# The stage of the last 48 rows as six jobs, with scores and values in column parts of the PE array

**Profiler page.** One profiled execution on the slowest core, in us unless ns is written; L12 is line 12 of the kernel. 1 busy time (PEld: TensorE's weight loads), 2 busy tenths in 40 slices (PEclk: granted clock), 3 DMA queues, 4 the chain that ended last, 5 costly groups with the idle time before them and its releaser, 6 DMA issues. The chain is left out here.

```text
span 1497.0 us, 20384 instructions
## 1 busy us (share of the span) xinstructions
PE 1280.3 (86%) x7382; PEld 934.7 (62%) x7382; DVE 670.8 (45%) x1145; ACT 516.0 (34%) x1008; POOL 195.3 (13%) x325
## 2 busy tenths in 40 slices
PE   5999999995999889887897959993799999999910
PEld 5999999994555555555555648872465555555510
DVE  4432044311666533563535244537355544554436
ACT  4321221111455533554121233210245454454412
POOL 1011200122200000000000012110122222122115
PEclk9999999997899955998999979995899999999965
DMA  5212211214100000001603362116699998999436
GB/s 174 91 43 92 79 48 61 69 56 152 37 1 1 1 15 7 15 8 44 224 0 113 127 181 105 61 43 258 236 333 317 324 330 313 328 318 325 161 151 221
DMA packets 75847, 204.46 MB, mean 137 GB/s; under 512 B 13385, under 2 KB 34121, under 8 KB 67328
## 3 DMA queue, kind: packets, MB, share of 16 engines
q1 hardware_dynamic: 60112, 168.38, 32.6%
q0 software_dynamic: 15664, 35.09, 6.4%
HBM read 183.90 MB, written 37.09 MB: 148 GB/s over the span
## 5 line engine op out<-in xcount | busy, mean ns | idle before, releaser
L554 PE MATMUL psP<-w_hi,xn_hi 128*128 128x256 f32 (+1 forms) x864 | 249.5, 289 | 3.1 <-DVE xn_lo L443 2.0
L554 PE MATMUL psP<-w_hi,xn_lo 128*128 128x256 f32 (+1 forms) x864 | 243.9, 282 | 0.0
L554 PE MATMUL psP<-w_lo,xn_hi 128*128 128x256 f32 (+1 forms) x864 | 243.6, 282 | 0.0
L2116 PE MATMUL psG<-w_gu,xgT 128*128 (+1 forms) x528 | 239.0, 596 | 2.3 <-DMA w_gu<-in_w_gate 1.2
L2116 PEld LDWEIGHTS psG<-w_gu,xgT 128*128 128x128 f32 x528 | 98.2, 191 | 101.4 <-issue 96.1
L554 PEld LDWEIGHTS psP<-w_hi,xn_hi 128*128 128x128 f32 (+1 forms) x864 | 158.2, 183 | 4.1 <-DVE xn_lo L443 2.4
L554 PEld LDWEIGHTS psP<-w_hi,xn_lo 128*128 128x128 f32 (+1 forms) x864 | 158.9, 184 | 0.0
L554 PEld LDWEIGHTS psP<-w_lo,xn_hi 128*128 128x128 f32 (+1 forms) x864 | 158.1, 183 | 0.0
L354 ACT ACTIVATE nat<-psP 128x256 f32<-128x256 f32 (+1 forms) x104 | 39.8, 383 | 234.1 <-PE psP L554 234.1
L2218 DVE TENSOR_TENSOR down_lo<-w_dn,down_hi 128x1024 fp32r<-128x1024 f32 x66 | 77.9, 1221 | 83.3 <-ACT down_hi L2160 83.3
L791 DVE TENSOR_TENSOR_SCAN E<-E,edge 128x257 f32<-128x257 f32 (+7 forms) x32 | 84.0, 2624 | 0.5 <-ACT E L759 0.5
(11 more groups left out here) (306 smaller groups left out, 2228.6 us busy)
## 6 DMA issues: line engine op xcount, KB each, us to landing
w_gu<-in_w_gate SPq DMA_DIRECT2D x33, 1024.0 KB, 6.9
w_gu<-in_w_up SPq DMA_DIRECT2D x33, 1024.0 KB, 7.4
w_dn<-in_w_down SPq DMA_DIRECT2D x33, 1024.0 KB, 7.6
w<-in_w_in SPq DMA_DIRECT2D x18, 512.0 KB, 3.5
y<-expert_rows SPq DMA_DIRECT2D x16, 512.0 KB, 5.8
Kc<-in_cache_sb_k SPq DMA_DIRECT2D x4, 1024.0 KB, 5.4
Vc<-in_cache_sb_v SPq DMA_DIRECT2D x8, 512.0 KB, 3.6
Kc<-in_cache_diff_k SPq DMA_DIRECT2D x4, 1024.0 KB, 8.5
```

The costliest lines, as they stand in the source:

```text
L554: last = nc.tensor.matmul(psP[0:m, u % NPS, 0:BW], x[:, c, tok], y[b % 2][:, c, :], start=first, stop=final)
L2116: last = nc.tensor.matmul(psG[:, :].rearrange("p (o g f) -> p o g f", o=1, g=2), xgT[:, c, :], gu5[:, ds(slot, 1), :, c, :], start=(c == 0 ...
```

**Timings so far.**

| what | us |
|---|---|
| median of 3 runs | 1495.56 (1489.22 to 1497.45) |
| profiled execution, its own time | 1498.82 |
| its span in the trace | 1497.0 |
| PE busy, whole span | 1280.3 (86%) |
| DVE busy, whole span | 670.8 (45%) |
| ACT busy, whole span | 516.0 (34%) |

**Task.**

```python
def stick_breaking_block(q, k, v, q_pos, k_pos):          # 8 heads of 64
    z = jnp.einsum('bqhd,bkhd->bhqk', q, k, preferred_element_type=jnp.float32) * (SB_DIM ** -0.5)
    visible = (k_pos[None, :] < q_pos[:, None])[None, None]
    log_keep = jnp.where(visible, -jax.nn.softplus(z), 0.0)
    between = lax.cumsum(log_keep, axis=3, reverse=True) - log_keep
    w = jnp.where(visible, jnp.exp(jax.nn.log_sigmoid(z) + between), 0.0)
    return jnp.einsum('bhqk,bkhd->bqhd', w, v.astype(jnp.float32))

def diff_attn_block(q, k, v, q_chunk, k_chunk, lam, subln_g, lam_init):   # 4 heads, two maps each, values of 128
    s = jnp.einsum('bqhd,bkhd->bhqk', q, k, preferred_element_type=jnp.float32) * (DF_DIM ** -0.5)
    visible = (k_chunk[None, :] <= q_chunk[:, None])[None, None]
    p = jax.nn.softmax(jnp.where(visible, s, -jnp.inf), axis=-1)
    B, _, Q, K = p.shape
    p = p.reshape(B, DF_HEADS, 2, Q, K)
    a = p[:, :, 0] - lam * p[:, :, 1]
    o = jnp.einsum('bhqk,bkhe->bqhe', a, v.astype(jnp.float32))
    return rms_norm(o, subln_g) * (1.0 - lam_init)
```

**Patch.** The tail has one job for sb and one for df: with 16 rows a head, two heads fill 32 columns, and its four pairs of heads lie in the four quarters of the partitions. The sample rows keep two jobs for sb and two for df. The query matrix of a pair is 32 columns wide for the tail and 64 for the sample rows; each pair's scores are one matmul that writes to its own quarter or half of the partitions. Values are one matmul for each 32 columns of weights, with 64 or 128 value columns, written to the quarter of that head or pair. The copies of transposed keys and weights are split between ScalarE and VectorE; the df scores are copied out of PSUM by VectorE in an instruction that also keeps the running minimum of their negative, in place of ScalarE's copy and a row maximum. Buffers: three banks for transposes (two before), four weight tiles (three), four value tiles (two). The order of TensorE's work is changed, and the results are stored in ten transfers in place of one. Three constants and two small VectorE instructions are added early in the kernel. The core of the diff:

```diff
                     for i in range(2):
                         p = 2 * (b % 2) + i
                         for half in range(2):
-                            c = 32 * (2 * (p % 2) + half)
+                            c = (hi - lo) * half
                             r = slice(64 * half, 64 * half + 64)
                             last = nc.vector.tensor_copy(g[f"qs_{group}_{who}"][r, p, c:c + hi - lo], ps[r, i, lo:hi])
...
-    jobs = [(who, grp, gi) for who in ("tail", "samp") for grp in ("sb", "df") for gi in range(2)]
+    jobs = [("tail", "sb", 0), ("tail", "df", 0), ("samp", "sb", 0), ("samp", "sb", 1), ("samp", "df", 0),
+            ("samp", "df", 1)]
...
+    NKT = PAST // P
+    NZ, NT_, NW, NV = 3, 3, 4, 4
...
+    def stick(j):
+        return jobs[j][1] == "sb"
+
+    def width(j):
+
+        return 64 if jobs[j][:2] == ("samp", "df") else P
+
+    units = [("k", "sb", n) for n in range(NKT // 2)]
+    units += [("w", 0, n) for n in range(len(groups(0)))]
+    units += [("k", "sb", n) for n in range(NKT // 2, NKT)]
+    units += [("w", 1, n) for n in range(len(groups(1)))]
+    units += [("k", "df", n) for n in range(NKT)]
+    units += [("w", j, n) for j in range(2, NJ) for n in range(len(groups(j)))]
+    unit_of = {x: u for u, x in enumerate(units)}
+    wgroup_of = {x: n for n, x in enumerate([x for x in units if x[0] == "w"])}
+
+    def by_scalar(x):
+
+        if x[0] == "k":
+            return x[1] == "sb" and x[2] < NKT // 2 or x[2] % 2 == 0
+        return x[1] in (1, 2, 3) or x[1] == 5 and x[2] % 2 == 1
...
-    Vc = [sb(st, f"Vc{i}", [P, 4, 256]) for i in range(2)]
+    Vc = [sb(st, f"Vc{i}", [P, 4, 256]) for i in range(NV)]
     zs = [sb(st, f"zs{i}", [P, NK]) for i in range(2)]
-    wT = [sb(st, f"wTs{i}", [P, 4, P]) for i in range(3)]
+    wT = [sb(st, f"wT8{i}", [P, 4, P]) for i in range(NW)]
     mix8 = sb(st, "mix8", [LAST, D])
-    nm = sb(st, "nms", [P, len(d_of)])
+    tmix = sb(st, "tmix", [P, P])
+    nm = sb(st, "nms", [P, 5, len(d_of)])
...
-        load_v(vloads[0])
-        load_v(vloads[1])
+        for x in vloads[:NV]:
+            load_v(x)
         sp.dma_start(g["w_out"][:, :, :], A["w_out"][0].rearrange("(c p) n -> p c n", p=P)[:, :, 0:512]) \
             .then_inc(g["w_out_in"], 16)
-        load_k(("df", 0))
-        load_k(("df", 1))
-        load_k(("df", 2))
-        load_k(("df", 3))
-        for x in vloads[2:]:
+        for n in range(NKT // 4):
+            load_k(("df", n))
+        for x in vloads[NV:]:
             load_v(x)
+        top = FULL * P
         sp.wait_ge(o_kept, NJ)
-        sp.dma_start(g["mixd"][FULL * P:NTOK, :], mix8[:, :]).then_inc(mix_stored, 16)
-        sp.wait_ge(mix_stored, 16)
+        sp.dma_start(g["mixd"][top:top + NS, 0:512], mix8[0:NS, 0:512]).then_inc(mix_stored, 16)
+        sp.dma_start(g["mixd"][top:NTOK, 512:D], mix8[:, 512:D]).then_inc(mix_stored, 16)
+        for p in range(HP):
+            for half in range(2):
+                c = P * p + 64 * half
+                sp.dma_start(g["mixd"][top + NS:NTOK, c:c + 64],
+                             tmix[32 * p + 16 * half:32 * p + 16 * half + TAIL, 64 * half:64 * half + 64]) \
+                    .then_inc(mix_stored, 16)
+        sp.wait_ge(mix_stored, 160)
...
         def scores(j):
             who, grp, gi = jobs[j]
             q = g[f"qs_{grp}_{who}"]
+            pairs, m = (range(HP), 32) if who == "tail" else (range(2 * gi, 2 * gi + 2), 64)
             for n, (a, b) in enumerate(chunks(j)):
                 c = chunk_of[(j, n)]
-                if c >= 3:
-                    pe.wait_ge(z_kept, c - 2)
+                if c >= NZ:
+                    before = chunk_list[c - NZ]
+                    if stick(before[0]):
+                        pe.wait_ge(sz_kept, sz_count[before])
+                    else:
+                        pe.wait_ge(dz_kept, dz_count[before])
                 own = b - a < 512
                 if who == "samp" and n == 0:
-                    pe.wait_ge(T_kept, use_of[("k", grp, NKT - 1)] + 1)
-                for pp in range(2):
+                    kept(("k", grp, NKT - 1))
+                    kept(("k", grp, NKT - 2))
+                masked = own and grp == "sb"
+                for x, p in enumerate(pairs):
                     if who == "tail":
-                        k = g["kT_" + grp][:, 2 * gi + pp, a:b]
+                        k = g["kT_" + grp][:, p, a:b]
                     else:
-                        k = g["kTnew_" + grp][:, 2 * gi + pp, :] if own else kTc[:, 2 * gi + pp, a:b]
-                    masked = own and grp == "sb"
-                    last = nc.tensor.matmul(psZ[:, c % 3, 0:b - a], q[:, 2 * gi + pp, :], k,
-                                            start=(pp == 0), stop=(pp == 1 and not masked))
+                        k = g["kTnew_" + grp][:, p, :] if own else kTc[:, p, a:b]
+                    last = nc.tensor.matmul(psZ[m * x:m * x + m, c % NZ, 0:b - a], q[:, p, :], k,
+                                            start=True, stop=not masked)
                 if masked:
-                    last = nc.tensor.matmul(psZ[:, c % 3, 0:b - a], g["ident"], g["new_mask"][:, 0:b - a],
-                                            start=False, stop=True)
+                    mask = g["tail_mask"] if who == "tail" else g["new_mask"]
+                    last = nc.tensor.matmul(psZ[:, c % NZ, 0:b - a], g["ident"], mask, start=False, stop=True)
                 last.then_inc(qk_full, 1)
...
         def values(j, n):
             who, grp, gi = jobs[j]
             gr = groups(j)
-            u = use_of[("w", j, n)]
-            M = P if grp == "sb" else 64
-            pe.wait_ge(T_kept, u + 1)
+            w = wgroup_of[("w", j, n)]
+            kept(("w", j, n))
             if n == 0 and j >= 2:
                 pe.wait_ge(o_kept, j - 1)
             if (j, n) in vload_of:
                 v = vload_of[(j, n)]
-                pe.wait_ge(v_in[v % 2], 16 * (v // 2 + 1))
-            f = slice(256 * gi, 256 * gi + 256)
+                pe.wait_ge(v_in[v % NV], 16 * (v // NV + 1))
+            heads = width(j) // 32
+            N = 64 if who == "samp" and grp == "sb" else P
             for x, (a, m) in enumerate(gr[n]):
-                if who == "tail":
-                    val = g["v_" + grp][:, a // P, f] if m == P else g["vtail_" + grp][0:m, f]
-                else:
-                    val = Vc[v % 2][:, x, :] if m == P else g["vnew_" + grp][0:m, f]
-                last = nc.tensor.matmul(psO[0:M, j % 2, 0:256], wT[wgroup_of[("w", j, n)] % 3][0:m, x, 0:M], val,
-                                        start=(n == 0 and x == 0), stop=(n == len(gr) - 1 and x == len(gr[n]) - 1))
+                for s in range(heads):
+                    if who == "tail":
+                        f = slice(P * s, P * s + P)
+                        val = g["v_" + grp][:, a // P, f] if m == P else g["vtail_" + grp][0:m, f]
+                    elif m == P:
+                        val = Vc[v % NV][:, x, N * s:N * s + N]
+                    else:
+                        val = g["vnew_" + grp][0:m, 256 * gi + N * s:256 * gi + N * s + N]
+                    last = nc.tensor.matmul(psO[32 * s:32 * s + 32, j % 2, 0:N], wT[w % NW][0:m, x, 32 * s:32 * s + 32],
+                                            val, start=(n == 0 and x == 0),
+                                            stop=(n == len(gr) - 1 and x == len(gr[n]) - 1))
             last.then_inc(pv_done, 1)
 
+        def weigh(j):
+            n_g = len(groups(j))
+            transposes(j, 0)
+            for n in range(1, n_g):
+                transposes(j, n)
+                values(j, n - 1)
+            values(j, n_g - 1)
+
         scores(0)
-        cache_keys("sb")
         scores(1)
-        for k in range(NJ):
-            n_g = len(groups(k))
-            transposes(k, 0)
-            for n in range(1, n_g):
-                transposes(k, n)
-                values(k, n - 1)
-            values(k, n_g - 1)
-            if k + 2 < NJ:
-                scores(k + 2)
-            if k + 2 == 5:
-                cache_keys("df")
+        cache_keys("sb", range(NKT // 2))
+        weigh(0)
+        cache_keys("sb", range(NKT // 2, NKT))
+        scores(2)
+        weigh(1)
+        scores(3)
+        cache_keys("df", range(NKT))
+        weigh(2)
+        scores(4)
+        weigh(3)
+        scores(5)
+        weigh(4)
+        weigh(5)
+
+    def keep_keys_on(eng, copy, x):
+
+        u = unit_of[x]
+        eng.wait_ge(T_full, u + 1)
+        if x[1] == "df":
+            eng.wait_ge(qk_full, chunk_of[(3, len(chunks(3)) - 1)] + 1)
+        return copy(kTc[:, :, P * x[2]:P * x[2] + P], psT[:, u % NT_, :].rearrange("p (c k) -> p c k", c=HP))
+
...
+        def copy(out, ps):
+            return nc.scalar.activation(out, ps, ACT.Copy)
+
+        def keep_sticks(j):
+            for n, (a, b) in enumerate(chunks(j)):
+                c = chunk_of[(j, n)]
```

(223 more changed lines are left out.)

75 lines of the change are left out of this document (29 added, 46 removed).

**Outcome.** The edit saved 4.2% of the run time.

The changed kernel takes 1426.65 us (median of 4 runs, 1420.11 to 1436.78) against 1493.82 us for the kernel before on the same chip: a ratio of 0.9575, 95% interval 0.953 to 0.9621, or 67 us less by the medians. The profiled execution took 1429.9 us, its span is 1427.8 us.

A forecast was written before the change was run, and what follows sets the result against it. TensorE's work was taken to bound the stage: scores 22 us, values near 10 and folds about 3 cut about 35 us; gaps give 5, scans and stores return 3 to 5. Forecast 1458 us, range 1437 to 1482.

The forecast's parts named there:

- TensorE sets the pace of the stage: Around the stage TensorE is busy 144.3 of 170 us, VectorE 67.7, so the sum goes by TensorE's work.
- The condition that the other engines keep up: In the stage, counting only TensorE's work holds as long as the other engines keep up; no size of its own.
- Overlap of scores: Score matmuls in different column parts overlap imperfectly: sample scores from twice 14.3 to about 17 us, tail 16 to 6; 22 us.
- the price of a narrow value matmul: Values grow from 208 to 552 instructions at 65 to 85 ns: 36 to 47 us against about 53, gain near 10.
- a narrow instruction might cost 130 ns with no overlap: Rival: column parts don't overlap, values take 71 us, scores keep theirs, time about 1509 us; chance of slower 0.03.
- Gaps: Split copies and deeper buffers in the stage should take some 5 us of gaps.
- The fold and transpose term: Folding and transposing the tail in one job each saves about 3 us: 32 folds become 16, half the tail transposes go.
- The ten stores: Ten small stores, together with scans now less hidden, give back some 3 to 5 us.

**Why the prediction was wrong.**

The main cause of the measured 67 us: matmuls that write to different column parts of the array run at the same time, which cuts TensorE's busy time on scores and values in the stage from 101.6 us to 45.6. The second cause: the copies out of PSUM are shared by two engines, so that TensorE hardly waits for them (1.4 us in the stage for copies of weights, against 8.9 us before). The runs that show it (granted clock and busy time of TensorE in the stage; idle is the rest of the stage):

| kernel | time, us | stage, us | busy, us | idle, us | clock |
|---|---|---|---|---|---|
| before | 1493.82 | 160.0 | 140.2 | 19.8 | 0.96 |
| changed | 1426.65 | 93.0 | 82.1 | 10.9 | 0.86 |
| changed, all values written to one quarter | 1447.51 | 112.8 | 103.5 | 9.3 | 0.97 |
| the same, and sample scores full width | 1459.27 | 126.2 | 117.5 | 8.7 | 0.98 |
| changed, all copies on VectorE | 1443.66 | 106.4 | 81.1 | 25.3 | 0.86 |
| all copies on VectorE, values in one quarter, sample scores full width | 1483.41 | 151.6 | 126.6 | 25.0 | 0.90 |
| before, with the column parts alone | 1466.45 | 135.8 | 100.6 | 35.2 | 0.86 |
| changed, buffer counts of before | 1433.30 | 101.6 | 81.6 | 20.0 | 0.90 |

Undoing the column parts of the values and of the sample scores cost 33 us with the copies shared, and 40 us (45 by the stage) with the copies all on VectorE; it shows as busy time. Undoing the split of the copies cost 17 us (13 by the stage) with the column parts and 24 us (25 by the stage) without; it shows as idle time, and where the parts were undone also as 9.1 us of busy time on the same instructions at a lower granted clock. With both undone only 0.4% of gain was left.

Point by point:

- That TensorE sets the pace of the stage was right: it was busy for 140.2 of 160.0 us, and 58 of the 67 us are work taken from it. The condition that the other engines keep up was not safe, as the gaps below show.
- Overlap of scores was expected, 22 us worth. It was 26.5 us (48.6 to 22.1); the size was a little low. The sample scores halved (28.6 to 15.4 us for their 512-key instructions), the tail's fell to a third (16.3 to 5.2 us).
- **The step that failed is the price of a narrow value matmul.** The prediction took 65 to 85 ns for each of the 552, near a row of an earlier stage where two halves of the array alternate (86 ns apiece with 128 columns moving), so 36 to 47 us in all and a gain near 10 us. Measured were 23.5 us, 43 ns on the average, and a gain of 29.5 us: 19.5 of the 31 us by which the forecast of 1458 us was too high. The price of two parts had been carried over to instructions most of which, 416 of the 552, alternate between four, and 272 of which move only 64 columns. With 128 columns moving, an instruction costs 116 ns of busy time where all write to one quarter (7.4 us for 64), 66 ns where two quarters alternate (8.4 us for 128, in the run with all copies on VectorE), and 34 ns where four do (2.2 us for 64). With 64 columns it is 62 ns in one quarter (15.8 us for 256) and 20 ns in four (5.2 us for 256). The granted clock was 1.00 in all five stretches. The Trainium skill, in "TensorEngine Tiling (Array Packing)", section "Theoretical Speedup", gives up to 2 times where the small dimension is at most 64 and up to 4 times where it is at most 32. The runs agree with that as a bound: 1.8 times for two parts, 3.4 and 3.0 times for four.
- That a narrow instruction might cost 130 ns with no overlap, and the kernel get slower, did not come. Even with all values written to one quarter, so that no two parts ran at the same time, they took 50.0 us, 91 ns apiece and less than the 53.0 us of the wide ones before.
- Gaps were given 5 us for split copies and deeper buffers. That was too little, and it was treated as a side term. Idle TensorE time in the stage fell by 9 us although there was far less work to hide behind. With all copies on VectorE the changed kernel's TensorE was idle for 25.3 us in place of 10.9, 14.4 us of it waiting for copies of weights, where it waits 1.4 us with the copies shared. The kernel before with the column parts alone gained only 26 us: TensorE had 40 us less to do, but was idle for 35 us, 20.6 us of it waiting for VectorE's copies of weights. The same page of the Trainium skill, section "PSUM Bottleneck", warns of this: after a speedup by tiling the copies out of PSUM may limit, and both ScalarE and VectorE should do them. The traces agree, with 25.3 us idle against 10.9 us. The buffers count too: with the old counts TensorE waited 10.8 us for loads of values, which it does not in the changed kernel.
- The fold and transpose term, 3 us, matches the trace (43.3 to 40.2 us) by luck. The prediction had it from the folds and the transposes of weights, and these took 21.9 us before and 21.6 after: in the changed kernel some of the folds ran at half clock. What fell were the transposes of the cached keys, from 21.4 to 18.6 us, which are as many as before. In the run with values in one quarter and sample scores full width, at a granted clock of 0.98, the folds and weight transposes took 18.1 us, so with the clock up the saving was there, near 4 us.
- The ten stores gave back 3.0 us (6.5 against 3.5 us from the last copy to the next stage's first load), at the low end of the 3 to 5 us expected.

What stays open: the shares of the two causes depend on which is undone first, since they hide behind one another, and only one order of VectorE's work was tried for the unsplit copies; one that puts copies ahead of scans might cost less. Shared copies without any of the rest were not run. Without the split, part of the cost (9.1 of 25.4 us, column parts undone) is a lower granted clock and not the waits themselves. The buffers are worth 7 us by the medians, 9 by the stage and 12 by the ratios of the times to the kernel before, which the intervals hardly separate from nothing. The remaining 0.4% is the six jobs, the tail's scores in quarters, VectorE's copies of the df scores, the order and the buffers together, with all copies of keys and weights on VectorE; they were not measured apart, nor, but for the buffers, with the copies shared.

**What to carry to other kernels.**

When heads or pairs fill only 32 or 64 columns of weights, write each to its own part of the partitions and issue neighbours to different parts: the price fell here nearly with the number of different parts in turn (116, 66 and 34 ns for one, two and four), so take it from a row with as many parts, not from one with fewer. Before adding up TensorE's saving, look at which copies and scans stand in the same queue behind each other: the kernel before, given the column parts alone, kept only 24 of 40 us of saved work, while TensorE waited for copies. Undo the parts of a change singly and together; here the column parts came to 33 or 40 us and the split copies to 17 or 24 us, by what else was undone. And a term that comes out right is checked row by row: here 3 us came from other instructions than expected.

**What the runs showed of the hardware beyond that.**

The faster kernel ran its stage at a lower granted TensorE clock: 0.86 against 0.96 before, and 0.97 with all values written to one quarter. The windows of 2 us of the changed kernel show how one such stretch begins and ends (window, length, busy us and instructions of PE, PEld, DVE, ACT, POOL, granted clock, DMA share, GB/s):

```profile
768.00:770.00 2.00, 2.00 (x12) 0.44 (x8) 0.00 (x0) 1.99 (x2) 0.00 (x0) 1.00 1.01 317
770.00:772.00 2.00, 0.18 (x2) 0.00 (x0) 0.75 (x4) 1.94 (x6) 0.00 (x0) 1.00 1.08 364
772.00:774.00 2.00, 1.45 (x8) 0.52 (x8) 1.76 (x5) 0.07 (x1) 0.00 (x0) 0.76 0.11 36
774.00:776.00 2.00, 2.00 (x15) 1.94 (x11) 1.27 (x6) 0.45 (x1) 0.00 (x0) 0.50 0.00 0
...
788.00:790.00 2.00, 2.00 (x17) 1.15 (x13) 0.26 (x1) 0.26 (x1) 0.00 (x0) 0.50 0.75 249
790.00:792.00 2.00, 2.00 (x20) 1.93 (x21) 0.42 (x1) 0.40 (x3) 0.00 (x0) 0.97 0.85 263
```

TensorE had been nearly idle between 770 and 772 us; then the clock fell to 0.50, which is 1.2 of 2.4 GHz, and stayed there through some 16 us of uninterrupted work. Earlier in the stage it went the same way: TensorE stood still from 742 to 744 us, waiting for keys from DRAM, and ran at 0.50 from 746 to 752 us. In the later stretch lie most of the df folds of the sample rows: 64 instructions took 12.0 us, against 8.4 us for the same 64 in the run with values in one quarter. The 128 df value matmuls took 11.9 us, against 8.4 us in the run with all copies on VectorE. By these two groups alone some 7 us are lost to the clock, as an estimate from these rows.

The idle time at 770 us comes from VectorE's order in the changed kernel, where VectorE copies the df scores. The small instructions for the fold of one job stand ahead of the score copies of the next, and they waited 7.3 us for ScalarE's exponentials; TensorE, which has three banks for scores, waited 2.4 us for the first copy:

```profile
771.18 0.16 DVE L1474 RECIPROCAL rZs<-Zs 128x1 f32<-128x1 f32 x1 [7.27 <-ACT zs L1374]
...
772.55 1.54 PE L1244 MATMUL psZ<-kTc,qs_df_samp 128*64 128x512 f32 x4 [2.37 <-DVE zs L1467]
```

No run tried the score copies first, so it is not shown that this would keep the clock up.
